# Half of a convolution layer's norm sums ahead of the last pair's banded products

### What does this kernel compute?

```python
def conv_mixer(h, w_in, dw, dw_b, ln_g, ln_b, w_out):
    a, b, g = jnp.split(h @ w_in, 3, axis=-1)
    u = a * jax.nn.sigmoid(b)
    u = lax.conv_general_dilated(u, dw[:, None, :], window_strides=(1,),
        padding=[(CONV_K // 2, CONV_K // 2)], feature_group_count=D_INNER) + dw_b   # width 31
    u = jax.nn.silu(layer_norm(u, ln_g, ln_b))
    return (u * jax.nn.silu(g)) @ w_out

def layer_norm(x, g, b):
    mu = jnp.mean(x, axis=-1, keepdims=True)
    var = jnp.mean(jnp.square(x - mu), axis=-1, keepdims=True)
    return (x - mu) * lax.rsqrt(var + EPS) * g + b
```

### Which lines change?

The order of the 48 sums becomes blocks 0 and 1 with tiles 0 to 11 first (as before), and the first 24 of them (`EARLY`), with their squares, go ahead of the banded products of pair 7. The four banks of those sums are claimed there and held to the end of the sums. Pair 7's products, the small modulation products among them and the first two gates take their banks from the rest of the ring, and the last block's second sum goes to bank 5.

```diff
-        SUMS = [(bi, ct) for cts in (range(12), range(12, 16)) for bi in BI for ct in cts]
+        SUMS = [(bi, ct) for bi in BI for ct in range(12)] + [(bi, ct) for bi in BI for ct in range(12, 16)]
+        EARLY = 24
...
# tensor_program, conv_dw
-                    py = claim(("y", l, ct, gq), ring=CONV)
+                    py = claim(("y", l, ct, gq), ring=not_summed(l) if ct >= 14 else CONV)
...
# tensor_program, conv_layer
+                    if pr == 7:
+                        for bi in range(2):
+                            claim(("mean", l, bi), ring=CONV)
+                            claim(("c2", l, bi), ring=CONV)
+                        conv_sums(l, range(EARLY))
                     for k in range(2):
                         conv_dw(l, 2 * pr + k)
-                        mod_drain(mods_after(pr, 2 + k))
-                for bi in BI:
-                    claim(("mean", l, bi), ring=CONV)
-                    claim(("c2", l, bi), ring=CONV)
-                for i, (bi, ct) in enumerate(SUMS):
+                        mod_drain(mods_after(pr, 2 + k), ring=not_summed(l) if pr == 7 else None)
+                claim(("mean", l, 2), ring=not_summed(l))
+                claim(("c2", l, 2), at=PSTAT)
+                conv_sums(l, range(EARLY, 48))
+                for i, (ct, bi) in enumerate(GATES):
...
+                    pg = claim(("g", l, ct, bi), ring=not_summed(l) if i < 2 else CONV)
...
+            def not_summed(l):
+                held = [banks.where[(name, l, bi)] for bi in BI for name in ("mean", "c2") if (name, l, bi) in banks.put_again]
+                return tuple(b for b in CONV if b not in held)
+
+            def conv_sums(l, which):
+                for i in which:
+                    bi, ct = SUMS[i]
...
# scalar_program, conv_layer
+                    if pr == 7:
+                        for i in range(0, EARLY, 2):
+                            conv_square(l, i)
                     for ct in (2 * pr, 2 * pr + 1):
                         conv_evict(l, j, ct)
-                for i in range(0, 48, 2):
+                for i in range(EARLY, 48, 2):
                     conv_square(l, i)
...
# vector_program, conv_layer
+                for i in range(1, EARLY, 2):
+                    conv_square(l, i)
                 mod_drain(2)
-                for i in range(1, 48, 2):
+                for i in range(EARLY + 1, 48, 2):
                     conv_square(l, i)
```

More of the change, by code:

```diff
@@ L78, in rewind @@
         self.holder = {}
+        self.put_again = set()
     def take_of(self, key, ring):
@@ L89, in put @@
         self.where[key] = bank
+        self.put_again.add(key)
         return bank, before
@@ L393, in claim, with mod_group @@
                 return ps[bank]
-            def mod_group(l, ot):
-                pm = claim(("mod", l, ot), ring=ALL if l == 2 and ot < 16 else CONV if l or ot >= 16 else TAIL)
+            def mod_group(l, ot, ring=None):
+                pm = claim(("mod", l, ot), ring=ring if ring else ALL if l == 2 and ot < 16 else CONV if l or ot >= 16 else TAIL)
                 if (l, ot // 16) == (0, 0):
@@ L407, in mod_group, with mod_drain @@
                 e.matmul(pm[:, 0:2], lhsT=w[:, 7, :], rhs=SCT[:, 7, :], start=False, stop=True).then_inc(*pe_done.mark(("mod", l, ot)))
-            def mod_drain(k):
+            def mod_drain(k, ring=None):
                 for _ in range(min(k, len(todo))):
-                    mod_group(*todo.pop(0))
+                    mod_group(*todo.pop(0), ring=ring)
             def rms_sum(l, kt, bi):
@@ L468, in conv_layer @@
                             mod_drain(mods_after(pr, k))
+                    if pr == 7:
[3 more added lines that the diff above has]
+                        conv_sums(l, range(EARLY))
                     for k in range(2):
                         conv_dw(l, 2 * pr + k)
-                        mod_drain(mods_after(pr, 2 + k))
-                for bi in BI:
-                    claim(("mean", l, bi), ring=CONV)
-                    claim(("c2", l, bi), ring=CONV)
-                for i, (bi, ct) in enumerate(SUMS):
+                        mod_drain(mods_after(pr, 2 + k), ring=not_summed(l) if pr == 7 else None)
[3 more added lines that the diff above has]
+                for i, (ct, bi) in enumerate(GATES):
+                    t0, n = BLKS[bi]
+                    pg = claim(("g", l, ct, bi), ring=not_summed(l) if i < 2 else CONV)
+                    q.wait_ge(wg_in[ct % 4], ("g", l, ct))
+                    for kt in range(7):
+                        e.matmul(pg[:, :n], lhsT=gate_weights(ct)[:, kt, :], rhs=HT[:, kt, t0:t0 + n], start=(kt == 0), stop=False)
+                    e.matmul(pg[:, :n], lhsT=gate_weights(ct)[:, 7, :], rhs=HT[:, 7, t0:t0 + n], start=False, stop=True).then_inc(*pe_done.mark(("g", l, ct, bi)))
+                tail(l, lambda ft, bi: conv_o(l, ft, bi))
+            def not_summed(l):
[4 more added lines that the diff above has]
+                    bi, ct = SUMS[i]
                     n = BLKS[bi][1]
@@ L482, in conv_layer @@
                     e.matmul(p2[:, :n], lhsT=ONESI[:], rhs=TB[i % 4][:, :n], start=(ct == 0), stop=(ct == 15)).then_inc(*pe_done.mark(("csqmm", l, i)))
[L483 to L490, removed]
             def conv_o(l, ft, bi):
```

### What did one profiled run look like?

How to read it: one execution, slowest core, us unless ns; L and a number is a source line. 1 busy time by engine, 2 the same in 40 slices (tenths; PEclk the granted TensorE clock), 3 DMA queues, 4 the chain that set the end, 5 groups by cost and what they waited for, 6 DMA issues and landing times.

```text
span 1683.5 us, 29339 instructions; the slowest of 8 cores (1669.7 to 1683.5 us)
## 1 busy us (share of the span) xinstructions
PE 1520.1 (90%) x9481; PEld 834.9 (50%) x9624; DVE 954.7 (57%) x1878; ACT 858.7 (51%) x1729; POOL 171.3 (10%) x287
## 2 busy tenths in 40 slices
PE   1699998989999998998978999899899999999994
PEld 0366665444544444444435666654354445544452
DVE  1354444982646565663864344389344657666586
ACT  1633335772565646346472233577454664464744
POOL 3011110210000101001201121111000010000000
PEclk9899999999999999999989999999999999999998
DMA  9679874762053654526833889644503535164143
GB/s 208 114 127 165 151 138 96 114 106 52 1 126 101 120 132 60 138 66 136 154 57 72 145 162 161 127 75 81 125 1 51 176 63 163 31 146 113 65 99 125
DMA packets 131523, 182.68 MB, mean 109 GB/s; under 512 B 11952, under 2 KB 59056, under 8 KB 131120
## 3 DMA queue, kind: packets, MB, share of 16 engines
q0 software_dynamic: 59968, 94.91, 36.4%
q1 hardware_dynamic: 71408, 85.89, 16.7%
HBM read 206.18 MB, written 47.19 MB: 151 GB/s over the span
## 4 chain that ended last, share of the span: by engine, by line
PE 68%; DVE 10%; DMA 7%; ACT 7%; issue 6%; SPq 1%; DVEq 0%; POOL 0%; ACTq 0%; POOLq 0%
PE ps L432 14%; PE ps L521 12%; PE ps L500 7%; PE ps L512 6%; PE ps L597 5%; PE ps L444 5%; PE ps L572 3%; DVE TFS L1103 3%; DMA XT<-xT 2%; DVE AR L1049 2%; PE ps L433 2%; PE ps L522 2%; PE ps L598 2%; DMA ADA<-rwout 2%; PE ps L558 1%
## 5 line engine op out<-in xcount | busy, mean ns | idle before, releaser
L521 PE MATMUL ps<-WB,HT 128*128 128x512 bf16 x1089 | 268.5, 385 | 11.5 <-ACT AR L889 4.3
L432 PE MATMUL ps<-HT,WA 128*128 128x512 bf16 (+1 forms) x1230 | 256.6, 350 | 15.5 <-DVE TFS L987 7.2
L1054 DVE SCALAR_TENSOR_TENSOR XT<-ps,MOD,XT 128x512 f32<-128x512 f32 (+1 forms) x240 | 150.4, 657 | 124.6 <-PE ps L502 74.6
L432 PEld LDWEIGHTS ps<-HT,WA 128*128 128x128 bf16 x1260 | 123.1, 99 | 122.6 <-issue 24.2
L521 PEld LDWEIGHTS ps<-WB,HT 128*128 128x128 bf16 x1120 | 109.8, 99 | 146.2 <-issue 23.4
L1009 DVE TENSOR_TENSOR WB<-ps,FST 128x512 bf16<-128x512 f32 (+1 forms) x96 | 57.7, 602 | 202.0 <-ACT FST L712 199.7
L712 ACT ACTIVATE FST<-ps 128x512 f32<-128x512 f32 (+1 forms) x96 | 50.4, 526 | 222.3 <-PE ps L433 214.6
L500 PE MATMUL ps<-AR 128*128 128x512 bf16 (+1 forms) x720 | 141.6, 350 | 11.7 <-ACT TB L674 9.4
L488 PE MATMUL ps<-HT,WA 128*128 128x512 bf16 (+1 forms) x662 | 135.8, 343 | 3.9 <-ACT TB L783 2.1
L512 PE MATMUL ps<-HT,WA 128*128 128x512 bf16 (+1 forms) x664 | 134.4, 343 | 2.1 <-DVE AR L1151 1.7
L674 ACT ACTIVATE TB<-XT 128x512 bf16<-128x512 f32 (+1 forms) x120 | 63.6, 555 | 120.8 <-DVE XT L1054 91.1
(11 more groups left out here) (193 smaller groups left out, 2577.4 us busy)
## 6 DMA issues: line engine op xcount, KB each, us to landing
st<-FST SPq DMA_DIRECT2D x160, 256.0 KB, 2.6
WA<-cwin POOLq DMA_DIRECT2D x92, 256.0 KB, 5.7
WB<-rwvg POOLq DMA_DIRECT2D x16, 1024.0 KB, 11.7
AR<-WB SPq DMA_DIRECT2D x128, 90.0 KB, 6.2
ADA<-adaw POOLq DMA_DIRECT2D x32, 256.0 KB, 7.6
FST<-adaw POOLq DMA_DIRECT2D x32, 256.0 KB, 7.4
AR<-cwout POOLq DMA_DIRECT2D x16, 512.0 KB, 7.1
WA<-rwqk POOLq DMA_DIRECT2D x32, 256.0 KB, 6.0
```

What stands on the lines that cost most here:

```text
L432: e.matmul(pa[:, :n], lhsT=w[:, kt, :], rhs=HT[:, kt, t0:t0 + n], start=(kt == 0), stop=False)
L521: e.matmul(pv[:], lhsT=HT[:, kt, t * 128:(t + 1) * 128], rhs=wv[:, kt, :], start=(kt == 0), stop=False)
L1054: e.scalar_tensor_tensor(out=XT[:, ft, t0:t0 + n], in0=pbank(key)[:, :n], scalar=MODS[l][:, 16 + ft, cond_of(bi):cond_of(bi) + 1], in1=XT[ ...
```

### How long did it take before?

| what | value |
|---|---|
| median of 3 runs | 1680.6 us |
| profiled execution: its own time | 1685.02 us |
| its span, slowest core (of 1669.7 to 1683.5) | 1683.5 us |
| TensorE matmul busy | 1520.1 us (90%) |
| VectorE / ScalarE busy | 954.7 us (57%) / 858.7 us (51%) |
| chain that ended last, by engine | PE 68%, DVE 10%, DMA 7%, ACT 7%, issue 6% |
| banded products (line 444), 1,280 matmuls | 99.1 us, idle before them 11.5 us, ended by DMA AR<-WB |

### What happened to the run time?

Slower: a run takes 0.96% more time than it did.

The changed kernel takes 1696.1 us (median of 4 runs, 1693.81 to 1700.6) against 1680.8 us: a ratio of 1.0096, 95% interval 1.0073 to 1.0119. It is slower, and inside the stated range. Its profiled execution took 1693.81 us, with spans of 1681.9 to 1692.3 us on the eight cores. In it the lines of the sums are L503 (mean) and L505 (square), those of the banded products L447, of the gates L488 and L489.

A forecast was written before the change was run, and what follows sets the result against it. TensorE, in program order, was taken to be held by transfers around the last pair's products. Losses of 6.5 and 4.6 us made 1680.6 + 11 = 1691.7, set to 1690.5 us as part may be absorbed; range 1684 to 1698.

The forecast's parts named there:

- The sums don't fit into the gap: Ahead of the last pair's banded products: 10.36 us of sums into at most 6.2 us; first-layer products end about 4.7 us later.
- The clock comes back for the products: Last pair's banded products, first convolution layer: kept at full clock, they get back 1.5 us or less.
- The transfer is exposed: Behind the last pair's products: only 2.6 us of sums left as cover, so TensorE stands idle for about 12 us.
- The last sums run at the lower clock: Last 12 sums (4.9 us), after the idle: half speed for the first stretch costs some 1.5 to 2 us.
- The first layer was sized too large: First convolution layer: loses 4.8 us by the delay plus 1.7 us by the lower clock, 6.5 us.
- The second layer was sized too small: Second convolution layer: transfers over some 2 us before TensorE needs them, so it loses 4.9 - 2 + 1.7 = 4.6 us.
- absorbed: Whole kernel: a part of the summed loss may be absorbed, so 1690.5 us was said instead of 1691.7.
- The strongest way to the other side: Both convolution layers: last transfer takes few microseconds without other loads, 4.5 plus 1.5 us gained in each, 1669 us; faster: chance 0.07.

### Why was the prediction right, and which terms were off?

The prediction said 9.9 us slower; measured were 15.3, 1696.1 against 1680.8 us. The direction and the mechanism were right, the size was not, and a part of what fits came by luck (below).

The main cause: the change takes the sums away from behind the last pair's banded products, where they covered the transfer of those products' outputs, and begins that transfer later. The transfer is long, 10.4 us (median) from its last issue to landing, because four weight loads share the DMA engines with it; with these held back until it had landed, the changed kernel took 1680.0 us. The stage in question runs from the last matmul for a and b to the first gate. In the two convolution layers together the first gate comes 11.2 us later (the stage takes 45.3 and 45.3 us instead of 40.1 and 39.4, means of eight cores). Of this 8.0 us is there when the products end (23.9 and 24.1 us instead of 20.2 and 19.8); 3.2 us is added behind them.

- **The sums don't fit into the gap.** The prediction had 10.36 us of sums in a gap of 6.2 us, less 1.3 us for the first squares, so that the products begin 5.5 us later. Measured: 5.5 us later in layer 0 and 6.1 in layer 2. It had them end 4.7 us later (4.8 and 4.9 in its sums), although 5.5 less the 1.5 us of clock that it gave back is 4.0; measured are 3.7 us in layer 0 and 4.3 in layer 2. Ten sums in place of 24 fit: the products then end 1.7 us earlier than before, and the kernel takes 1680.8 us, the same as before (ratio 0.9999, 0.9989 to 1.0009). With no sum moved and only the four banks claimed early it takes 1680.7 us. So it is the excess of moved work over the gap that costs.
- **The clock comes back for the products.** The prediction gave 1.5 us or less in each layer. The first 40 matmuls took 3.00 us instead of 4.55 on the slowest cores. Right.
- **The transfer is exposed.** The prediction had TensorE idle for about 12 us. Measured: 10.7 and 10.2 us on average, 12.09 on the slowest core, where it waited up to 2.1 us before. Holding four weight loads back until the transfer had landed shortened it to 2.6 us behind its last issue and the wait to 2.9 and 2.8, and the changed kernel from 1696.1 to 1680.0 us. The same edit in the kernel before changed nothing (1682.0 us, ratio 1.0000), as 13 us of sums stood before this wait there.
- **The last sums run at the lower clock.** The prediction gave 1.7 us in each layer. The clock granted on the slowest core was 0.55, near the lower level of 1.2 GHz, in the 3.8 us behind the wait, and from the end of the wait to the first gate it took 6.8 and 6.9 us on average, where one core of the kernel before took 4.9 behind its wait of 2.14 us: 2.0 us. With 40 matmuls whose result nobody reads put into the wait, half of the 16 cases (8 cores, two layers) took 4.9 again. The Trainium skill, "TensorE: Matmul & The Clock Gate", section "What's actually happening", says that a gate passes half or all of a 2.4 GHz clock by how busy TensorE has lately been; the filled wait agrees, with 1.00 granted behind a remaining wait of 0.81 us and 0.58 behind one of 3.63.
- **The first layer was sized too large.** The prediction had 6.5 us; the stage lost 5.3. It read the core that was slowest before, whose stage took 41.5 us where the mean of the eight cores is 40.1; on that core the change cost 4.3 us. That 6.5 and 4.6 add up to 11.1, and the measured 5.3 and 5.9 to 11.2, is luck: two errors cancel.
- **The second layer was sized too small.** This is the step that failed: that in the second layer the transfers are over some 2 us before TensorE needs them, so that it loses 4.6 us. It lost 5.9 us. The spare 2 us were read from one core's DMA share, while in the same trace three of the eight cores waited 0.6 to 1.7 us for that transfer; with the change TensorE waits 10.2 us for that transfer too, almost as in the first layer. Nor was any of the sum absorbed, which the prediction used to go from 1691.7 to 1690.5.
- **3 to 4 us are not located.** The median rose by 15.3 us, and the mean of all cores over the runs by 14.9 us (1688.4 against 1673.5). A second set of runs of the change gave 13.7 (1687.3 against 1673.6). The stage gives 11.2 and the gates behind it 0.3 us in each layer. The profiled execution of before was itself a long one (1677.2 us as the mean of its cores), which hides the rest when the two traces are set side by side. Against the trace with only the banks held (1673.7) the change (1687.1) is 13.4 us longer: 11.3 in the stage, 0.6 in the gates, 2.1 in the first retention layer, which has no edit. But that layer takes 428.2 to 432.8 us (means of eight cores) in the traces of the three kernels that move no sum, and 430.4 with the change, so its 2.1 us may be scatter. The cause of the rest stays open.
- **The strongest way to the other side** was a transfer that gets through in a few microseconds once it meets no loads, with 1669 us. The change does not bring that about: in the kernel the first of the weight loads waits for the end of the last products, so the loads move with the transfer. With the loads held back the transfer did get through in 2.6 us, but the time was 1680.0 us: the products still ended 3.7 to 4.3 us later, and 2.8 us of waiting and, in 11 of the 16 cases, the slow clock behind it remained. The stage was 2.5 and 2.7 us shorter than in the kernel before, not 6 us in each layer.

### What carries over to other kernels?

Work that can be moved into a gap is often the cover of the next transfer: compare what is moved with the gap (10.4 us against 5), and what is left behind with that transfer's time from its last issue to landing (2.8 us against 10 and more). Where a small transfer stands on the critical path, look at what is issued in the same microsecond on the other queues first: here one wait ahead of four weight loads won back the whole 15 us that the bad order cost. In an order that hides the transfer the same wait is worth nothing.

### What did the runs show of the hardware?

- A transfer of 0.66 MB, issued in eight pieces of 80 KB with 1,152 packets of some 570 bytes, landed 2.6 to 3.6 us behind its last issue alone and 8.5 to 11.8 us behind it beside weight loads in packets of 1.9 KB, in the median four times as late. In the 12 us of that wait on the slowest core the loads took 80% of the 16 engines' time and the small packets 15%. In 6 us of it 497 packets of the loads and 509 of the transfer went through, about one for one, though one of the loads holds an engine some 0.19 us and a small one 0.04 (estimates from these shares and counts). The Trainium skill, "DMA: Bandwidth & Descriptors", section "Queues, rings and completion order", says that each DMA engine goes round its queue rows and drains a whole packet of one before it goes on to the next. The even counts agree with taking turns; whether a packet in the trace is the unit of a turn wasn't tested.
- With the weight loads held back, a wait of 2.73 us behind twelve narrow sums was followed by matmuls of 0.59 to 0.63 us, while one of 2.14 us in the kernel before, also behind twelve narrow sums, was followed by 0.38. The length of a wait alone did not tell the clock: with these loads held back, waits of 2.4 to 3.3 us left 4.9 us to the first gate on some cores and up to 7.6 on others. Behind 40 matmuls of 512 columns, put into the wait of the changed kernel, a remaining wait of 1.16 us left 4.9 us at a granted clock of 1.00, and one of 1.44 us left 6.6, at 0.69 in the first 3.8 of them.
